# Input loaded in two parts around the first weight slab, small loads on GpSimd's queue, and half of the row products moved behind two recurrence tiles

### What is the reference?

```python
xn = rmsnorm(h, norm_mix_g)
proj = xn @ w_in + b_in
lru_x, lru_g, q, k, v, g_lru, g_attn = jnp.split(proj, IN_OFFSETS, axis=-1)
y_lru = rglru_branch(lru_x, lru_g, conv_w, conv_b, w_rg, b_rg, w_ig, b_ig, lru_L)
q = partial_rope(rmsnorm(q, q_norm_g), cos, sin)
k = partial_rope(rmsnorm(k, k_norm_g), cos, sin)
y_attn = sliding_window_attention(q, k, v, attn_sinks)
merged = sigmoid(g_lru) * (y_lru @ w_o_lru) + sigmoid(g_attn) * (y_attn @ w_o_attn)
h = h + merged @ w_out
hn = rmsnorm(h, norm_ffn_g)
h = h + peer_ffn(hn, peer_w_q, peer_b_q, peer_sub_keys, peer_u, peer_v)
# peer_ffn: product keys choose experts; act = gelu(x . u[expert]); out = sum gate * act * v[expert]
```

### What does the change do?

The input goes in two loads of four blocks (8 KB per partition) instead of eight of one block (2 KB): the first ahead of the first slab, the second behind it. The three small loads of rows and marks go over GpSimd's queue, with semaphores of their own, and so do `mat` and `gw`, issued once the input has landed. TensorE makes the marks first, then three of the six row products; the other three run behind the first two recurrence tiles, in place of the two kv blocks that stood there, in banks that the first ones have left. ScalarE copies `carried` first, makes `w_hi` of the first slab between the fourth and the fifth block of `x_hi`, and copies the row products out behind the squares. VectorE makes `w_lo` of the first slab behind the fourth block of `x_lo`.

```diff
@@ from line 275 of the kernel before @@
 
 
         STAT, INV_RMS, OUT_BANK = 5, 4, 1
-        ROW_BANK, ROW_CHUNKS, REAL_BANK, REAL_AT = 2, (N_ROW + HALF - 1) // HALF, 0, 0
+        ROW_BANKS, ROW_CHUNKS, REAL_BANK = (2, 3, 4, 2, 3, 7), (N_ROW + HALF - 1) // HALF, 5
+        EARLY_CHUNKS = 3
 
 
         early_ready = [sem(f"early_ready{i}") for i in range(len(EARLY))]
@@ from line 285 of the kernel before @@
         second_hi_ready = sem("second_hi_ready")
         w_hi_ready, w_lo_ready, x_hi_ready, x_lo_ready = (
             sem("w_hi_ready"), sem("w_lo_ready"), sem("x_hi_ready"), sem("x_lo_ready"))
-        x_loaded = [sem(f"x_loaded{k}") for k in range(KB)]
+        x_loaded = [sem(f"x_loaded{part}") for part in range(2)]
+        eye_loaded, real_loaded = sem("eye_loaded"), sem("real_loaded")
         vec_loaded, mat_loaded, row_loaded = sem("vec_loaded"), sem("mat_loaded"), sem("row_loaded")
         row_mm, row_spread = sem("row_mm"), sem("row_spread")
         gw_loaded, h1_loaded = sem("gw_loaded"), sem("h1_loaded")
@@ from line 376 of the kernel before @@
 
         @block.sync
         def _(sp):
-            sp.dma_start(row_pair, rows.rearrange("(h t) n -> h t n", h=2)[:, 0, :]).then_inc(row_loaded, 16)
-            sp.dma_start(pair_eye, late_halves[:, EYE:EYE + P]).then_inc(row_loaded, 16)
-            sp.dma_start(real_pair, real[0:2, :]).then_inc(row_loaded, 16)
+            def input_part(part):
+                ks = slice(KB // 2 * part, KB // 2 * (part + 1))
+                sp.dma_start(ib[:, ks, :], x_t[:, ks, :]).then_inc(x_loaded[part], 16)
+
             sp.dma_start(vec[:], vecs).then_inc(vec_loaded, 16)
+            input_part(0)
             for key in ISSUE_ORDER:
                 i = SLAB[key]
                 if i == SLAB["pq0", 0]:
@@ from line 402 of the kernel before @@
                     sp.wait_ge(w_lo_ready if what == "split" else slab_used, n)
                 sp.dma_start(place(key), slabs[i]).then_inc(loaded(key)[0], 16)
                 if i == 0:
-                    for k in range(KB):
-                        sp.dma_start(ib[:, k, :], x_t[:, k, :]).then_inc(x_loaded[k], 16)
-                if i == 1:
-                    sp.dma_start(mat[:], mats).then_inc(mat_loaded, 16)
-                if i == SLAB["lru", 2]:
-                    sp.dma_start(gw[:], gates_w).then_inc(gw_loaded, 16)
+                    input_part(1)
             sp.wait_ge(out_ready, 1)
             sp.dma_start(out, hn[:]).then_inc(out_stored, 16)
             sp.wait_ge(out_stored, 16)
@@ from line 415 of the kernel before @@
 
         @block.gpsimd
         def _(pool):
+            pool.dma_start(row_pair, rows.rearrange("(h t) n -> h t n", h=2)[:, 0, :]).then_inc(row_loaded, 16)
+            pool.dma_start(pair_eye, late_halves[:, EYE:EYE + P]).then_inc(eye_loaded, 16)
+            pool.dma_start(real_pair, real[0:2, :]).then_inc(real_loaded, 16)
+
+            pool.wait_ge(x_loaded[1], 16)
+            pool.dma_start(mat[:], mats).then_inc(mat_loaded, 16)
+            pool.dma_start(gw[:], gates_w).then_inc(gw_loaded, 16)
             n_u = n_v = 0
             used_by = []
             for batch in range(2 * ROUNDS):
@@ from line 455 of the kernel before @@
 
                 for c in chunks:
                     n = min(HALF, N_ROW - HALF * c)
-                    act.wait_ge(row_mm, c + 1)
-                    a(row[:, HALF * c:HALF * c + n], bank[ROW_BANK + c][:, 0:n], ACT.Copy).then_inc(row_spread, 1)
+                    act.wait_ge(row_mm, c + 2)
+                    a(row[:, HALF * c:HALF * c + n], bank[ROW_BANKS[c]][:, 0:n], ACT.Copy).then_inc(row_spread, 1)
 
             def upper(m):
                 act.wait_ge(*loaded(("lru", m)))
@@ from line 465 of the kernel before @@
                     act.wait_ge(lru_done, m - 1)
                 a(w_hi[:, m % 2, :], place(("lru", m)), ACT.Copy).then_inc(w_hi_ready, 1)
 
-            spread_rows(range(2))
-            upper(0)
-            spread_rows(range(2, ROW_CHUNKS))
-            act.wait_ge(row_mm, ROW_CHUNKS + 1)
-            a(carried[:], bank[REAL_BANK][:, REAL_AT:REAL_AT + CORES - 1], ACT.Copy).then_inc(row_spread, 1)
-
+            act.wait_ge(row_mm, 1)
+            a(carried[:], bank[REAL_BANK][:, 0:CORES - 1], ACT.Copy).then_inc(row_spread, 1)
             act.wait_ge(vec_loaded, 16)
             for k in range(KB):
-                act.wait_ge(x_loaded[k], 16)
+                if k % (KB // 2) == 0:
+                    act.wait_ge(x_loaded[k // (KB // 2)], 16)
                 a(x_hi[:, k, :], ib[:, k, :], ACT.Copy, scale=col("g_mix", k)).then_inc(x_hi_ready, 1)
+                if k == KB // 2 - 1:
+                    upper(0)
             for k in range(KB):
                 a(square_of(k), ib[:, k, :], ACT.Square).then_inc(sq_act, 1)
+            spread_rows(range(EARLY_CHUNKS))
             act.wait_ge(ms_ready, 1)
             a(tok_rms[:], tok_rms[:], ACT.Sqrt).then_inc(rms_ready, 1)
             act.wait_ge(spread_rms, 1)
             a(inv_rms[:], bank[INV_RMS][:], ACT.Copy).then_inc(inv_rms_ready, 1)
+            spread_rows(range(EARLY_CHUNKS, ROW_CHUNKS))
 
             def gate_sigmoids(m):
                 if m >= PLACES:
@@ from line 698 of the kernel before @@
                 v.scalar_tensor_tensor(out=ib[:, m, :], in0=ib[:, m, :], scalar=1.0, in1=xc[:, m % PLACES, :],
                                        op0=ALU.add, op1=ALU.mult).then_inc(gated, 1)
 
-            lower(0)
             for k in range(KB):
+                if k == KB // 2:
+                    lower(0)
                 dve.wait_ge(x_hi_ready, k + 1)
                 v.scalar_tensor_tensor(out=x_lo[:, k, :], in0=ib[:, k, :], scalar=col("g_mix", k),
                                        in1=x_hi[:, k, :].bitcast(F32), op0=ALU.mult, op1=ALU.subtract)\
@@ from line 861 of the kernel before @@
                 v.tensor_tensor(y_t[:, at, :], bank[5][:].rearrange("p (j h t) -> p h j t", j=4, h=2)[:, h, :, :],
                                 ib[:, at, T - OWN:T], ALU.mult).then_inc(y_ready, 1)
 
-            dve.wait_ge(row_spread, ROW_CHUNKS + 1)
+            dve.wait_ge(row_spread, 1)
             v.tensor_scalar(unreal[:, 1:CORES], carried[:], -1.0, None, ALU.add)
             decay_rates(1)
             dve.wait_ge(inv_rms_ready, 1)
@@ from line 877 of the kernel before @@
             lower(3)
             taps(2)
             gate_product(1)
+            dve.wait_ge(row_spread, ROW_CHUNKS + 1)
             add_bias("kv", kv[:], of_near)
             dve.wait_ge(sum_read, READ["kv"])
             head_squares(kv[:, 0:KV], N_KV, 0)
@@ from line 1226 of the kernel before @@
 
             pe.wait_ge(consts_ready, 1)
             mm(bank[7][:], zeros[:, 0:P], zeros, start=True, stop=True)
-            pe.wait_ge(row_loaded, 48)
-            for c in range(ROW_CHUNKS):
-                n = min(HALF, N_ROW - HALF * c)
-                mm(bank[ROW_BANK + c][:, 0:n], pair_eye, row_pair[:, HALF * c:HALF * c + n], start=True, stop=True)\
-                    .then_inc(row_mm, 1)
-            mm(bank[REAL_BANK][:, REAL_AT:REAL_AT + CORES - 1], pair_eye, real_pair[:, OWN - 1:T - 1:OWN],
-               start=True, stop=True).then_inc(row_mm, 1)
+            def row_products(chunks):
+
+                for c in chunks:
+                    n = min(HALF, N_ROW - HALF * c)
+                    mm(bank[ROW_BANKS[c]][:, 0:n], pair_eye, row_pair[:, HALF * c:HALF * c + n], start=True, stop=True)\
+                        .then_inc(row_mm, 1)
+
+            pe.wait_ge(eye_loaded, 16)
+            pe.wait_ge(real_loaded, 16)
+            mm(bank[REAL_BANK][:, 0:CORES - 1], pair_eye, real_pair[:, OWN - 1:T - 1:OWN], start=True, stop=True)\
+                .then_inc(row_mm, 1)
+            pe.wait_ge(row_loaded, 16)
+            row_products(range(EARLY_CHUNKS))
             first_tile()
             lru_tile(1)
-            pe.wait_ge(row_spread, ROW_CHUNKS + 1)
+            pe.wait_ge(row_spread, 1)
             pe.wait_ge(ss_ready, 1)
             squares = rb[:, PLACES - 1, :]
             for b in range(4):
@@ from line 1243 of the kernel before @@
             for h in range(2):
                 last = mm(bank[STAT][OWN * h:OWN * (h + 1), 4:5], squares[:, T - OWN:T], ones[:], start=True, stop=True)
             last.then_inc(sum_ready, 1)
-            pe.wait_ge(near_ready, 1)
-            kv_slabs(range(2))
+            pe.wait_ge(row_spread, EARLY_CHUNKS + 1)
+            row_products(range(EARLY_CHUNKS, ROW_CHUNKS))
 
             pe.wait_ge(mat_loaded, 16)
             pe.wait_ge(inv_ready, 1)
@@ from line 1252 of the kernel before @@
                 last = mm(bank[INV_RMS][:, P * b:P * (b + 1)], tok_rms[:, b:b + 1].to_broadcast([P, P]), ident,
                           start=True, stop=True)
             last.then_inc(spread_rms, 1)
-            kv_slabs(range(2, KB))
+            pe.wait_ge(near_ready, 1)
+            kv_slabs(range(KB))
```

(1 more changed line is left out.)

### What did one profiled run look like?

One profiled execution on the slowest core, in us unless ns is written; L12 is line 12 of the kernel. 1 busy time (PEld: TensorE's weight loads), 2 busy tenths in 40 slices (PEclk: granted clock), 3 DMA queues, 4 the chain that ended last, 5 costly groups with the idle time before them and its releaser, 6 DMA issues.

```text
span 378.5 us, 3682 instructions; the slowest of 8 cores (372.2 to 378.5 us)
## 1 busy us (share of the span) xinstructions
PE 248.7 (66%) x1250; PEld 115.8 (31%) x1250; DVE 223.6 (59%) x516; ACT 109.8 (29%) x176; POOL 136.9 (36%) x132
## 2 busy tenths in 40 slices
PE   8899999999999798493742803706307308128076
PEld 3585555555634466371100201101001002001031
DVE  1696597959898637339746068572289470560550
ACT  4752589596589303145100001100001100000000
POOL 0000000000000002745467656676574775665640
PEclk9999999999999999766775855866956857857779
DMA  6999999999999999999999999999999999999992
GB/s 109 351 317 329 338 324 316 331 319 281 278 328 330 334 345 306 300 301 318 319 279 312 301 319 311 316 323 318 326 327 307 329 305 332 316 318 288 289 371 81
DMA packets 32584, 115.85 MB, mean 306 GB/s; under 512 B 3626, under 2 KB 3884, under 8 KB 32434
## 3 DMA queue, kind: packets, MB, share of 16 engines
q0 software_dynamic: 18432, 67.12, 55.4%
q1 hardware_dynamic: 14132, 48.49, 40.0%
HBM read 115.33 MB, written 0.26 MB: 305 GB/s over the span
## 4 chain that ended last, share of the span: by engine, by line
DMA 36%; PE 35%; issue 12%; POOL 10%; ACT 5%; DVE 3%; POOLq 0%; DVEq 0%; ACTq 0%
DMA ring<-v_emb,expert 10%; DMA rows_in<-u_emb,expert 8%; PE bank L1187 7%; PE bank L1209 6%; DMA rows_early<-v_emb,expert 6%; DMA rows_early<-u_emb,expert 4%; POOL rows_in L442 4%; DMA rows_rout<-u_emb,expert 4%; PE bank L1163 3%; DMA ring<-u_emb,expert 3%; PE bank L1432 3%; PE bank L1328 3%; POOL ring L442 3%; PE bank L1232 2%; POOL rows_early L442 2%
## 5 line engine op out<-in xcount | busy, mean ns | idle before, releaser
L442 POOL DMA_INDIRECT rows_in<-u_emb,expert x21 | 19.8, 945 | 158.7 <-DVE expert L1018 148.8
L1432 PE MATMUL bank<-ring,w_sel 128*64 128x512 f32 x100 | 32.3, 787 | 46.8 <-DVE w_sel L1120 26.0
L1106 DVE CUSTOM_DVE_ANT_0 ring<-ring,x_wide 128x1024 f32<-128x1024 f32 x26 | 31.9, 1225 | 48.2 <-DMA ring<-u_emb,expert 33.6
L622 ACT ACTIVATE acts<-dots 128x8 f32<-128x8 f32 x8 | 1.7, 209 | 157.0 <-DVEq L1109 157.0
L1432 PE MATMUL bank<-rows_early,w_sel 128*64 128x512 f32 x64 | 22.8, 834 | 33.1 <-DVE w_sel L1120 27.6
L1432 PE MATMUL bank<-rows_in,w_sel 128*64 128x512 f32 x76 | 23.0, 737 | 23.4 <-DVE w_sel L1120 21.5
L442 POOL DMA_INDIRECT ring<-v_emb,expert x25 | 29.9, 1195 | 10.6 <-issue 7.8
L1106 DVE CUSTOM_DVE_ANT_0 rows_in<-rows_in,x_wide 128x1024 f32<-128x1024 f32 x21 | 25.2, 1223 | 10.3 <-DMA rows_in<-u_emb,expert 10.0
L442 POOL DMA_INDIRECT ring<-u_emb,expert x26 | 24.4, 938 | 18.9 <-issue 9.4
L1432 PEld LDWEIGHTS bank<-ring,w_sel 128*64 128x64 f32 x100 | 7.8, 173 | 71.9 <-DVE w_sel L1120 28.5
L1209 PE MATMUL bank<-ring,xg_near 128*64 128x512 f32 x128 | 29.2, 598 | 0.0
(11 more groups left out here) (269 smaller groups left out, 467.3 us busy)
## 6 DMA issues: line engine op xcount, KB each, us to landing
ring<-slabs SPq DMA_DIRECT2D x75, 512.0 KB, 16.2
rows_early<-slabs SPq DMA_DIRECT2D x8, 512.0 KB, 11.2
ib<-x_t SPq DMA_DIRECT2D x8, 256.0 KB, 8.7
keys<-sub_keys SPq DMA_DIRECT2D x1, 1024.0 KB, 12.1
gw<-gates_w SPq DMA_DIRECT2D x1, 512.0 KB, 17.0
rows_wide<-slabs SPq DMA_DIRECT2D x1, 512.0 KB, 8.9
ring<-u_emb,expert POOLq DMA_INDIRECT x26
ring<-v_emb,expert POOLq DMA_INDIRECT x25
```

The source lines that it names most:

```text
L442: pool.indirect_dma_start(rows_of(i), None, (u_emb, v_emb)[table], bass.IndirectOffsetOnAxis(expert[:, r, GROUPS * h2 + g:GROUPS * h2 + g ...
L622: a(acts[:, batch % 2, :], dots[:, batch % 2, :], ACT.Gelu_apprx_tanh).then_inc(acts_ready, 1)
L1106: v.tensor_tensor_reduce(slot, slot, x_wide[:], 1.0, 0.0, ALU.mult, ALU.add, dots[:, batch % 2, g:g + 1]).then_inc(dot_done, 1)
L1432: last = mm(bank[OUT_BANK][OWN * h:OWN * (h + 1), :], w_sel[:, batch % 2, g, :], rows_of(i)[:, HALF * h:HALF * (h + 1)], start=(batch == 0 ...
```

### How long did it take before?

| | |
|---|---|
| median of 3 runs | 379.29 us (378.64 to 382.07) |
| profiled execution, span of its slowest core | 378.5 us (cores 372.2 to 378.5) |
| TensorE matmul / VectorE / ScalarE / GpSimd busy | 66% / 59% / 29% / 36% |
| DMA, moved over the span | 115.85 MB, mean 306 GB/s |
| of it, gathers on GpSimd's queue | 67.12 MB, 55.4% of 16 engines' span |
| of it, SyncE's queue | 48.49 MB, 40.0% |

### Faster or slower?

The edit cost 1.6% of the run time.

The kernel became slower: 1.0159 times the kernel before, with a 95% interval of 1.0118 to 1.0201, on a chip where the kernel before had a median of 379.77 us. That is about 6.0 us.

A forecast was written before the change was run, and what follows sets the result against it. It took TensorE's chain as the bound at the start, with DMA engines at 0.98 behind; TensorE gains nothing, or up to 2 us, and 1 to 2 us of DMA gain survive against 379.29: 377.8 us, range 375.0 to 380.5.

The forecast's parts named there:

- The start: Ahead of the first tile: first half of the input lands near 7 us, tile begins near 11, about 3 us earlier.
- The three products that left the front: Ahead of the first tile: six row products take about 8.9 us; three of them, some 5.1 us, leave.
- without a gap from the row products on: TensorE is the chain where the change acts, working without a gap from the row products to 107 us.
- The rate of TensorE at the start: Matmuls at the first tile come every 0.43 us, only later every 0.22; the saving depends on when the rate doubles.
- The likeliest case: Rate doubles near 20.6 us as before: only 1.6 us saved, late products cost 1.9, TensorE gains nothing.
- its other case: The rate rises earlier, with the first tile: TensorE gains up to 2 us.
- The strongest way to a slower time: TensorE idles before its first tile, fast rate comes later: 4 us delay costs 2; with gathers shifted, 381.5 us.
- The late products: Three row products behind the tiles cost 1.9 us at the fast rate and take over the norm's waiting time.
- The DMA engines: Large input pieces fill 3.6 to 12.5 us with 0.9 MB more; 1 to 2 us survive into the gathers.
- both must move earlier: A gain at the start reaches the end only if the DMA engines also move bytes earlier.

### Why was the prediction wrong?

The forecast was 377.8 us (375.0 to 380.5), most likely within 1% of 379.29. Measured was a ratio of 1.0159 to the kernel before, slower by about 6.0 us.

**The main cause.** The change makes TensorE's chain late by 5.7 us on the mean of the cores (7.1 on the slowest) by the time it reaches the first q block, and the end follows by about the same amount. Three things make it late: the first tile waits for small loads that now land late, three row products are added behind the first two tiles, and on six of eight cores the granted clock falls to 0.50 at them. On the mean of the cores the second tile starts 1.9 us late, the three products add 1.9 (2.13, less 0.19 that the kv blocks save by standing together), and the fall of the clock, with a slower spreading of the norm, adds 1.9.

Four kernels and the changed one, each against the kernel before on its own chip (the starts against those of the trace before: first q block 36.6 us, first gather 149.5 us):

| kernel | first q block, mean of 8 cores | against before | first gather, mean | against before | ratio | in us |
|---|---|---|---|---|---|---|
| the change | 42.3 us | +5.7 | 156.1 us | +6.6 | 1.0159 (1.0118 to 1.0201) | +6.0 |
| the same, late products each between kv blocks | 42.2 | +5.5 | 154.0 | +4.6 | 1.0160 (1.0125 to 1.0196) | +6.0 |
| late products with 128 rows in place of two | 40.2 | +3.6 | 152.6 | +3.1 | 1.0079 (1.0050 to 1.0107) | +3.0 |
| that, and small loads first on SyncE's queue | 36.8 | +0.2 | 149.1 | -0.4 | 1.001, no interval | +0.4 |
| all six products ahead of the first tile, small loads first on SyncE's queue | 35.7 | -0.9 | 147.8 | -1.7 | 0.9961 (0.9930 to 0.9993) | -1.5 |

The differences between these kernels price the same three parts, counted from the last row and not from the kernel before. The clock that falls at the late products is 0.8% (1.0159 to 1.0079, about 3 us; the intervals do not touch). The small loads that land late are 0.7% (to 1.001, about 2.6 us; with them early the first tile starts at 11.7 to 13.6 us, before that of the kernel before). The three products behind the tiles are the 0.5% from there to 0.9961 (about 1.9 us; they take 2.13 at the full clock). The last two sizes lean on the 1.001, which has no interval. The second row does not follow its starts as closely as the others: its gathers are late by 4.6 us and its end by 6.0, and why is open.

**The start: missed.** The prediction let the first half of the input land near 7 us, and the first tile begin near 11. The half landed near 9.1 us (issued at 1.19, 7.9 to land). The tile did not even wait for that. Its chain stood on the small loads (bias rows, their selector, the marks of real frames), for whose landing the prediction had no term: on GpSimd's queue, beside 2.5 MB from SyncE, they landed at 10.3 us, TensorE makes the marks and three row products from them before the first tile, and ScalarE copies the marks ahead of the input. The first tile began at 16.35, where it had begun at 14.07. With the small loads first on SyncE's queue and all products ahead it began at 13.3 to 13.9, and when the input waited for them, the same loads on GpSimd's queue had landed at 5.2 us. By the Trainium skill ("DMA: Bandwidth & Descriptors", "Issuing engines are not separate DMA queues"), loads issued by different engines run on the same 16 DMA engines and interleave; the trace agrees as to the sharing, with 5.2 us when the input is held back and 10.3 beside it.

Two readings of the kernel before were off as well, without weight in the sum. The three products that left the front were put at 5.1 us; that is what the three that stayed take (5.32), and those that left are two of full width and one of 128 columns, about 4.0 us at the slow rate. And TensorE did not work without a gap from the row products on: before the first tile its chain ran over ScalarE (start us, us, what):

```profile
12.48 0.68 ACT row L459 x2
13.21 0.73 ACT x_hi L477
14.07 4.90 PE bank L1172 x10
```

**The rate of TensorE at the start: missed.** The likeliest case was that the passes (a pass is one matmul record of the trace, of 512 columns) double their rate near 20.6 us whatever happens, so that TensorE gains nothing from an earlier tile. The rate follows the tile. In the kernel before it doubles at 17.4 to 20.5 us on the eight cores (mean 18.8), the first tile starting at 14.05 to 14.91; with the change at 18.9 to 22.6 (mean 20.5), the tile starting at 16.25 to 17.07; with the small loads early and the late products at full height at 15.5 to 18.6 (mean 16.8), the tile starting at 11.65 to 13.61. The prediction had this as its other case, worth up to 2 us; since the tile came later and not earlier, it worked the other way. The strongest way to a slower time that it named, a fast rate that comes later, is thus a part of the loss, but the smaller part: the second tile starts 1.9 us later on the mean (24.1 against 22.2), out of 5.7. The idle time before the tile, which it gave as the reason, was there (TensorE stood still from 3.6 to 10.5 us), but the rate doubled no later behind the tile for it: 2.7 to 6.1 us after its start, in the kernel before 3.4 to 6.4.

**The late products: the size was missed, and a fall of the clock had no term.** The three row products put behind the tiles were to cost 1.9 us and nothing in waiting. At the full clock they take 2.13. But on six of eight cores the granted clock went from 1.00 to 0.50 (2.4 to 1.2 GHz) while they ran or up to 1.3 us behind them, with TensorE busy in every microsecond. On the slowest core they took 3.12 us, the spreading of the norm 2.00 for 0.89, and the kv blocks 8.27 for 6.87. With operands of 128 rows in the same place, the clock stayed at 1.00 on all cores. The trace before had a hint: 9 us of two-row products, with TensorE busy, had not brought the fast rate, on any core; it came 3.4 to 6.4 us behind the start of the first tile of full height. By the Trainium skill ("TensorE: Matmul & The Clock Gate", "What's actually happening"), the throttled state is the default and activity releases it. The trace agrees that there are the two levels; but the clock fell here on an engine that the profile shows busy all the time, and there the measurement decides.

**The DMA engines: the gain did not survive.** The prediction gave them 0.9 MB more from 3.6 to 12.5 us, and 1 to 2 us at the end. They moved 259 GB/s there against 211, which over 8.9 us is 0.4 MB. Then the ring was full: a place comes free when TensorE has used a slab, TensorE was late, and from 75 to 107 us the DMA engines were busy 0.76 of the time against 0.96, at 247 GB/s against 297. That is 1.6 MB less over 32 us, nearly four times the head start. On the mean of the cores, 30.6 MB had been moved by 107 us against 32.4, and the 1.8 MB that were missing are 5.8 us at the kernel's mean of 306 GB/s (an estimate), close to the loss. With all six products ahead it was 32.7 MB, and with early small loads and products of 128 rows 32.3. So this was a consequence of the late chain and not a cause. The prediction had said that both must move earlier; it then let the DMA gain stand without TensorE.

### What carries over to other kernels?

A load is not early because it is small or goes over another engine's queue: what an engine's first work waits for is issued ahead of the bulk, not beside it. Price a matmul not only by its passes but also by what it does to the clock of the work behind it: here the two-row products stood well at the start, where matmuls came at half the rate anyhow (a two-row one in 0.89 us, late in the kernel in 0.43) and TensorE had nothing else to do. And where slabs go through a ring that TensorE empties, a head start of the DMA engines is lost as soon as the ring is full; only what makes TensorE earlier makes them earlier.

### What was unexpected in the hardware?

- The granted clock fell to 0.50 with TensorE busy all the time, during or just behind products of two rows, on six of eight cores, and on 16 of 24 over the three kernels that have them together in this place; it fell on two of eight with kv blocks between them, and on none with operands of 128 rows (two kernels, 16 cores), nor where kv blocks stood in that place (the kernel before and the one with all six ahead).
- Of eight cores running the same program, some lost the clock and some did not, which spreads the first q block from 40.75 to 44.85 us. The two that had not lost it were the first to end (375.8 and 376.8 us), the two that lost it longest the last (381.7 and 382.0).
- Small loads of 26 KB in all took 2.6 to 3.5 us to land with the input held back and 7.8 to 8.0 us beside 2.5 MB.
- Passes of two rows and of 128 rows, two of each in turn, came every 0.53 us at the full clock, where kv passes among their like come every 0.43 us.
